# Last mLSTM head of a two-layer trunk: inputs used in place, two tiles split earlier, norm by token halves, root chains in PSUM

## Chip, cores and metric

One core of one Trainium2 chip runs the kernel. The metric is device time in microseconds (us), the median of several executions. TensorE is PE, VectorE DVE, ScalarE ACT, GpSimd POOL, and SyncE (SP) issues the DMAs.

## The reference

Two pre-norm residual layers over x (1024 tokens of 1024 features, float32). Layer 0 mixes tokens with an mLSTM of four heads, layer 1 with differential attention of eight heads. After each mixer comes a squared-ReLU MLP (4096 wide), and a last RMSNorm. For the change, the mLSTM matters. For each head it runs over chunks of 128 tokens with a carried state (c_in, n_in):

```python
num = einsum(p, v) + scale * einsum(q, c_in)
den = sum(p) + scale * einsum(q, n_in)
h = num / maximum(abs(den), exp(-m_t))
hs = rmsnorm(h, norm_g)                # over the head's 256 values
out = (sigmoid(o) * hs) @ w_out        # then h = x + out
```

## The kernel before, in words

**Tiling.** Features lie on the 128 partitions, tokens along the free axis, in two halves of 512 (HALF). A projection goes by panels of 128 output features; a panel is two half panels (one for each token half) of eight contraction tiles. Every float32 product is three matmuls, high by high, low by high, high by low, so operands are first split into a high and a low part. A half panel is 24 matmuls (L790 to L806) into one bank of `dps`; `half_done` counts them, and `evac` counts the halves that DVE has taken out of PSUM. Panels 1 to 24 are the mLSTM's input (six for each head: two of values, one of keys, one of queries, two of the output gate), panels 25 to 32 its output product. POOL splits the weight panels (`split`, L649), two slots in turn, a panel as soon as the panel before the last has left its slot; SP loads them in the same order.

**The start (L1008 to L1062).** The first RMSNorm's root is worked out by DVE (`norm`, L1690; `rsqrt`, L1677) from sums that PE makes, and goes back to PE, which broadcasts it (L843) after four tiles of panel 1. Then DVE and ACT work out the gates of all heads in one chain (L2086 to L2128, L1514 to L1527) while PE runs panels 1 to 4; DVE takes these out of PSUM between the gate steps (`mlstm_takes`, in the loop at L2115 ahead of chunks 3 and 6, and after it). PE transposes the gates (L1040) and goes on with panels 5 and 6.

**A head.** `mlstm_core` exists on PE (L1052), ACT (L1529) and DVE (L2164). DVE copies values, keys and queries from `m_next` to `m_cur` (L2167), so that the next head's panels can be written while this head runs. Then nine steps: PE transposes the chunk's keys and values (L1066, L1068) and multiplies keys by queries (L1069); ACT scales and copies them (L1543, L1544) and makes the decay (L1547, an exponential); DVE masks (L2180); PE forms the chunk's output and state (L1081 to L1085); ACT copies the output to `hn` and squares it (L1552, L1553); DVE carries the state (L2187, L2190). Behind the last chunk DVE works out the norm's factor for all eight chunks in 17 linked operations on 8 values a partition (L2198 to L2206 with `rsqrt`), scales `hn` (L2209), PE transposes it back (L1093), and DVE multiplies by gain and gate into `h` (L2218). In heads 0 to 2 PE fills all waits with the next head's panels (`feed`). In the last head (L1108) there is no such work; PE instead takes tiles 0 to 5 of output panel 25 (`early_tile`, L978), at the steps in `EARLY_AT`.

**Ahead of the output product.** POOL splits y tiles 0 to 5, which heads 0 to 2 have finished, from `h` into `one` (`split_early`, L692; L707 high, L715 low). `one` still holds the projection's input, so this waits for panel 24. Tiles 6 and 7, the last head's, are split by ACT and DVE (L1294, L1733). Then PE finishes panel 25 (`out_product`, L989): both halves' late tiles, then panel 26, then the rest in a loop. SP reloads the residual into `h` tile by tile (L535), and only then loads panels 27 on. DVE adds each half panel to `h` (`add_h`, L1717), ACT squares it and makes the MLP's first operand (`emit`, L1272, L1278), DVE adds the squares up (L1670) and makes the low part (L1673).

```python
            split(g, 1, (g + 1) // 2)          # POOL, g = 25
            split_early(layer)
            split(g + 1, 0, (g + 1) // 2)
            pairs(g + 2, g + 8)
```

## Time and profile before

| | us |
|---|---|
| median of 3 runs | 2360.54 (2359.26 to 2362.14) |
| the profiled execution, its own time | 2363.38 |
| its span, first to last instruction | 2361.6 |
| PE busy in the span | 2268.3 (96%) |
| DVE, ACT, POOL busy | 1587.0, 891.6, 871.2 |

The mean granted TensorE clock is 0.983 of full speed. The span is divided in the profile by engines (busy time), by stretches (windows with the granted clock) and by the chain of work that ended last. An engine that is busy on average 96% can still stand idle for long in one stage, so the rows below come from single stretches.

### The profile page before, as it was taken

To read this page: it belongs to the slowest core of one execution; us is meant where nothing else is said; L and a number is where in the kernel's file an instruction comes from. 1 tells how busy PE (TensorE), PEld (TensorE's weight loads), DVE (VectorE), ACT (ScalarE), POOL (GpSimd) and SP (SyncE) were. 2 spreads that over 40 slices of the span, in tenths; PEclk is the share of its full clock that TensorE was granted. 3 is DMA by queue.
4 is the path that set the end of the run, shared out by engine and by line. 5 is a ranking of instruction groups with operands and counts; after the bars stand their busy time and mean duration, and the time that the engine had idled before them with its cause. 6 is when DMAs were issued, how large, how long until landed. Compare 5 with 4: busy or idle time off the path is not lost.

```text
span 2361.6 us, 28659 instructions
## 1 busy us (share of the span) xinstructions
PE 2268.3 (96%) x10569; PEld 1877.0 (79%) x10569; DVE 1587.0 (67%) x1993; ACT 891.6 (38%) x1471; POOL 871.2 (37%) x666
## 2 busy tenths in 40 slices
PE   6999997899999999999899999987999999999998
PEld 5788886787888888888788888866878888888887
DVE  7734433569939759479466667775579759578396
ACT  3231122135334234345154444453145334343345
POOL 5434437310214233231566666656400233233320
PEclk9999998999999999999999999998999999999999
DMA  6111111346262451620422222212345442633601
GB/s 181 38 44 36 36 41 57 88 165 246 72 244 94 160 193 58 235 104 10 152 72 63 68 65 66 68 39 79 106 178 196 160 180 70 231 127 110 244 1 72
DMA packets 128834, 262.62 MB, mean 111 GB/s; under 512 B 7217, under 2 KB 81122, under 8 KB 121314
## 3 DMA queue, kind: packets, MB, share of 16 engines
q1 hardware_dynamic: 128290, 260.13, 32.6%
q8 instruction: 65, 1.06, 0.2%
q10 hardware_dynamic: 448, 1.18, 0.1%
q14 instruction: 31, 0.25, 0.0%
HBM read 202.56 MB, written 41.94 MB: 104 GB/s over the span
## 4 chain that ended last, share of the span: by engine, by line
PE 82%; DVE 8%; POOL 5%; ACT 2%; issue 2%; DMA 0%; ACTq 0%; SPq 0%; POOLq 0%; DVEq 0%
PE aps L938 10%; PE aps L940 10%; PE aps L942 10%; PE dps L820 6%; PE dps L822 6%; PE dps L821 6%; PE mps L940 3%; PE dps L940 3%; PE mps L942 3%; PE dps L942 3%; PE mps L938 3%; PE dps L938 3%; PE dps L802 3%; PE dps L804 3%; PE dps L803 3%; PE mps L1173 2%
## 5 line engine op out<-in xcount | busy, mean ns | idle before, releaser
L667 POOL TENSOR_TENSOR w_hi<-w_raw,ones 128x256 fp32r<-128x256 f32 (+1 forms) x124 | 167.2, 1370 | 397.7 <-PE dps L822 248.4
L820 PE MATMUL dps<-one_hi,w_hi 128*128 128x512 f32 x608 | 255.5, 420 | 0.8 <-POOL w_lo L672 0.8
L938 PE MATMUL aps<-b_ring,w_hi 128*128 128x512 f32 x640 | 249.9, 390 | 2.0 <-issue 2.0
L942 PE MATMUL aps<-b_ring,w_hi 128*128 128x512 f32 x640 | 249.1, 389 | 0.0
L940 PE MATMUL aps<-b_ring,w_lo 128*128 128x512 f32 x640 | 249.0, 389 | 0.0
L822 PE MATMUL dps<-one_lo,w_hi 128*128 128x512 f32 x608 | 239.1, 393 | 0.0
L821 PE MATMUL dps<-one_hi,w_lo 128*128 128x512 f32 x608 | 238.5, 392 | 0.0
L1776 DVE TENSOR_TENSOR b_ring<-h,b_ring 128x1024 fp32r<-128x1024 f32 x120 | 206.4, 1726 | 5.6 <-ACT b_ring L1362 5.6
L759 POOL TENSOR_TENSOR s_blk<-s_blk,a 128x1024 f32<-128x1024 f32 x24 | 68.6, 2859 | 377.9 <-DVE w_lo L1758 251.5
L672 POOL TENSOR_TENSOR w_lo<-w_raw,w_hi 128x256 fp32r<-128x256 f32 (+1 forms) x124 | 171.5, 1404 | 4.8
L802 PE MATMUL dps<-one_hi,w_hi 128*128 128x512 f32 x384 | 152.6, 397 | 9.0 <-POOL w_lo L672 4.2
L751 POOL TENSOR_TENSOR s_blk<-a,a22u 128x1024 f32<-128x1024 f32 x12 | 34.4, 2867 | 338.9 <-DMA a<-in_w_up 331.9
L938 PE MATMUL aps<-b_ring,a_hi 128*128 128x512 f32 x384 | 150.7, 392 | 5.6 <-DVE b_ring L1776 4.6
L803 PE MATMUL dps<-one_hi,w_lo 128*128 128x512 f32 x384 | 151.2, 394 | 0.0
L804 PE MATMUL dps<-one_lo,w_hi 128*128 128x512 f32 x384 | 151.0, 393 | 0.0
L940 PE MATMUL aps<-b_ring,a_lo 128*128 128x512 f32 x384 | 150.1, 391 | 0.0
L942 PE MATMUL aps<-b_ring,a_hi 128*128 128x512 f32 x384 | 150.0, 391 | 0.0
L938 PEld LDWEIGHTS aps<-b_ring,w_hi 128*128 128x128 f32 x640 | 120.1, 188 | 29.6 <-issue 4.9
L942 PEld LDWEIGHTS aps<-b_ring,w_hi 128*128 128x128 f32 x640 | 120.1, 188 | 25.0
L940 PEld LDWEIGHTS aps<-b_ring,w_lo 128*128 128x128 f32 x640 | 120.2, 188 | 24.7
L1362 ACT ACTIVATE b_ring<-h 128x1024 fp32r<-128x1024 f32 x112 | 116.4, 1048 | 49.9 <-DVE h L1811 34.9
L822 PEld LDWEIGHTS dps<-one_lo,w_hi 128*128 128x128 f32 x608 | 114.5, 188 | 25.6
(309 smaller groups left out, 5571.9 us busy)
## 6 DMA issues: line engine op xcount, KB each, us to landing
b_ring<-xs SPq DMA_DIRECT2D x42, 2048.0 KB, 7.9
xs<-b_ring SPq DMA_DIRECT2D x14, 2048.0 KB, 7.4
a<-in_w_up SPq DMA_DIRECT2D x16, 1024.0 KB, 5.4
a<-in_w_down SPq DMA_DIRECT2D x16, 1024.0 KB, 7.7
w_raw<-in_mlstm_w_in SPq DMA_DIRECT2D x24, 512.0 KB, 4.0
w_raw<-in_diff_w_in SPq DMA_DIRECT2D x24, 512.0 KB, 3.9
...
```

The lines of the kernel that those rows point to most:

```text
L667: last = nc.gpsimd.tensor_tensor(w_hi[:, slot, cut], w_raw[:, slot, cut], ones[:, :].unsqueeze(1).broadcast_to([P, piece, P]), ALU.mult)
L672: last = nc.gpsimd.tensor_tensor(w_lo[:, slot, cut], w_raw[:, slot, cut], w_hi[:, slot, cut].bitcast(f32), ALU.subtract)
L802: nc.tensor.matmul(dps[:, half], w_hi[:, slot, k], rh, start=(n == 0), stop=False)
L803: nc.tensor.matmul(dps[:, half], w_lo[:, slot, k], rh, start=False, stop=False)
L804: last = nc.tensor.matmul(dps[:, half], w_hi[:, slot, k], rl, start=False, stop=(n == NT - 1))
L820: nc.tensor.matmul(dps[:, half], w_hi[:, slot, k], rh, start=(k == 0), stop=False)
L821: nc.tensor.matmul(dps[:, half], w_lo[:, slot, k], rh, start=False, stop=False)
L822: last = nc.tensor.matmul(dps[:, half], w_hi[:, slot, k], rl, start=False, stop=(k == NT - 1))
L938: nc.tensor.matmul(to[:, n], wh, ring[:, 0, k], start=new and k == 0, stop=False, skip_group_check=not new)
L940: nc.tensor.matmul(to[:, n], wl, ring[:, 0, k], start=False, stop=False, skip_group_check=not new)
L942: last = nc.tensor.matmul(to[:, n], wh, ring[:, 1, k], start=False, stop=(k == 3), skip_group_check=not new)
L1776: last = nc.vector.tensor_tensor(lo, tiles_of(src, q), hi, ALU.subtract)
```

## The change

- **Inputs in place.** The last head reads `m_next` itself. `m_cur` is then free from the end of head 2 on; `b_ring[2]` is laid over it and holds the split y tiles 0 and 1, which POOL makes ahead of panel 25's split, once head 2's chunks are done. `EARLY_AT` moves two steps forward.
- **Order on ACT.** The last head's gate sigmoids come in two parts, the first as soon as 1.5 of the two gate panels are taken, the second after the first half of y is split; each chunk's decay is made a step earlier.
- **Norm by token halves.** DVE works out the factor of chunks 0 to 3 during steps 5 to 7, of chunks 4 to 7 behind the first half's take. PE transposes the first half, finishes panel 25's first half, runs the first half of panel 26 with the second half's transposes after its fourth tile, then panel 25's second half, then panel 26's. SP loads panels 27 and 28 between the reloads; POOL splits panel 27 only when panel 25's second half is done.
- **Roots.** All reciprocal roots take half the argument, in three rearranged Newton steps whose scratch lies in PSUM. A head's factor has 14 linked operations for 17; the squares go to SBUF. The floor is exp(-2m), compared with den squared.
- **Gates.** Three takes move within the loop over chunks.

```diff
-  EARLY_AT = [[3, 4, 5, 6, 7, 8], [3, 4, 5, 6, 7, 8, 8]]
+  EARLY_AT = [[1, 2, 3, 4, 5, 6], [3, 4, 5, 6, 7, 8, 8]]
+  IN_RING = [2, 0]
...
-  b_ring = [sb(f"b_ring{j}", [P, 2, 4, HALF], f32r) for j in range(3)]
+  rings = {j: sb(f"b_ring{j}", [P, 2, 4, HALF], f32r) for j in (0, 2, 1)}
+  b_ring = [rings[j] for j in range(3)]
+  def y_parts(layer):
+      def part(which):
+          def at(d, half):
+              return b_ring[2][:, which, 2 * d + half] if d < IN_RING[layer] else piece(one[which], d, half)
+          return at
+      return part(0), part(1)
...
+  if layer == 0 and t in (2, 6):
+      p = 2 + t // 6
+      load_panel(G_OUT[0] + p, (G_OUT[0] + p) % 2, tiles(w, p * P))
...
+      done = first_reloaded if t < IN_RING[layer] else reloaded[t >= EARLY[layer]]
+      sp.dma_start(h[:, t], hspill[:, t]).then_inc(done, 16)
+  with sp.Fori(2 if layer == 0 else 1, 4) as i:
...
+  def split_early(layer, start, end):
+      hi, lo = y_parts(layer)
+      if start == IN_RING[layer]:
+          pool.wait_ge(half_done, 2 * G_OUT[layer])
+          if layer == 1:
+              pool.wait_ge(on_ready, AH - 1)
+      elif start < end:
+          pool.wait_ge(p_ready, 8 * (MH - 1))
+      for t in range(start, end):
...
+  split_early(layer, 0, IN_RING[layer])
   split(g, 1, (g + 1) // 2)
-  split_early(layer)
+  split_early(layer, IN_RING[layer], EARLY[layer])
   split(g + 1, 0, (g + 1) // 2)
-  pairs(g + 2, g + 8)
+  if layer == 0:
+      pool.wait_ge(half_done, 2 * (g + 1) + 1)
+      split(g + 2, 1, (g + 3) // 2)
+      split(g + 3, 0, (g + 3) // 2)
+      pairs(g + 4, g + 8)
+  else:
+      pairs(g + 2, g + 8)
...
+  pe.wait_ge(evac, 2 * g + half - 1 if taken is None else taken)
...
+  def out_product(layer, between=None):
       g = G_OUT[layer]
-      for half in range(2):
-          for k in range(EARLY[layer], NT):
-              pe.wait_ge(hid_ready, HID_OUT[layer] + LATE[layer] * half + k - EARLY[layer] + 1)
-              last = out_tile(layer, half, k)
-          last.then_inc(half_done, 1)
-      panels(g, g % 2, 2, *one, skip=1)
+      y = y_parts(layer)
+      late_tiles(layer, 0)
+      if between is None:
+          late_tiles(layer, 1)
+          panels(g, g % 2, 2, *y, skip=1)
+      else:
+          half_panel(g + 1, (g + 1) % 2, 0, *y, hooks={3: between})
+          late_tiles(layer, 1)
+          half_panel(g + 1, (g + 1) % 2, 1, *y, taken=2 * g + 3)
       with pe.Fori(1, 4) as i:
-          panels(g + 2 * i, g % 2, 2, *one)
...
+  def last_y(half, j, to):
+      n = 2 * half + j + 1
+      pe.wait_ge(hy_ready, 2 * (MH - 1) + n)
+      for c in range(4):
+          last = nc.tensor.transpose(to[:, c * P:(c + 1) * P], hn[:, 4 * half + c, j * P:(j + 1) * P], ident[:, :])
+      last.then_inc(hy_done, 1)
+  def last_second_half():
+      last_y(1, 0, aps[:, 1])
+      pe.wait_ge(num_out, 8 * MH)
+      last_y(1, 1, aps[:, 2])
+  pe.wait_ge(evac, 2 * (G_MIX[0] + 6 * (MH - 1) + 4))
+  mlstm_chunks(MH - 1, (m_next[:, 2], m_next[:, 0:2], m_next[:, 3]), lambda n: None,
+               lambda s, half: early_tile(0, s, half))
+  last_y(0, 0, mps[:, 1])
+  last_y(0, 1, aps[:, 0])
+  out_product(0, last_second_half)
...
+  added = 2 * (g + d) + half + 1
+  if e == 1 and (d, half) == (0, 1):
+      added += 1
+  emit(e, d, half, 16 * e + 2 * d + half, evac, added)
...
-  nc.scalar.activation(g_out[32:32 + MH], g_afloor, ACT.Exp)
+  nc.scalar.activation(g_out[32:32 + MH], g_afloor, ACT.Exp, scale=2.0)
...
-              nc.scalar.activation(mps[:, 1, b * MV:(b + 1) * MV], aps[:, 2 + b, 0:MV], ACT.Square,
-                                   accum_out=small[:, 3, c:c + 1]).then_inc(num_out, 1)
-  with act.Fori(0, MH) as hd:
+              nc.scalar.activation(flat(relu[:, :, :])[:, b * MV:(b + 1) * MV], aps[:, 2 + b, 0:MV], ACT.Square,
+                                   scale=(0.5 / MV) ** 0.5, accum_out=small[:, 3, c:c + 1]).then_inc(num_out, 1)
+  def mlstm_last():
+      hd = MH - 1
+      g = G_MIX[0] + 6 * hd
+      act.wait_ge(evac, 2 * (g + 5) + 1)
+      nc.scalar.activation(mo[:, 0], mo[:, 0], ACT.Sigmoid)
+      nc.scalar.activation(mo[:, 1, 0:HALF], mo[:, 1, 0:HALF], ACT.Sigmoid).then_inc(sig_ready, 1)
+      act.wait_ge(nm_ready, hd + 1)
+      def decay(c):
+          nc.scalar.activation(em[:, c % 2], nm[:, c // 4, (c % 4) * P:(c % 4 + 1) * P], ACT.Exp,
+                               bias=cols[:, 0, c, hd:hd + 1]).then_inc(e_ready, 1)
+      decay(0)
...
+          if c >= 1:
+              act.wait_ge(p_ready, n)
+          decay(c + 1)
+  if s >= 1:
...
+  def last_sigmoid():
+      act.wait_ge(evac, 2 * G_OUT[0])
+      nc.scalar.activation(mo[:, 1, HALF:S], mo[:, 1, HALF:S], ACT.Sigmoid).then_inc(sig_ready, 1)
+  with act.Fori(0, MH - 1) as hd:
       mlstm_core(hd)
-  split_y(0)
+  mlstm_last()
+  split_y(0, between=last_sigmoid)
...
+  def rsqrt_seed(v, y):
+      ch.link(nc.vector.tensor_scalar(y.bitcast(i32), v.bitcast(i32), -0.5,
+                                      float(0x5F3759DF - 0x400000 - 0x80000000), ALU.mult, ALU.add))
+  def rsqrt_step(v, y, t):
+      ch.link(nc.vector.tensor_tensor(t, v, y, ALU.mult))
+      ch.link(nc.vector.tensor_tensor(t, t, y, ALU.mult))
+      return nc.vector.scalar_tensor_tensor(y, t, -1.5, y, ALU.add, ALU.mult)
+  def rsqrt_of_twice(v, y, t):
+      rsqrt_seed(v, y)
+      ch.link(rsqrt_step(v, y, t))
+      ch.link(rsqrt_step(v, y, t))
+      return rsqrt_step(v, y, t)
+  def scratch(bank, start, size=NB):
+      return [bank[:, start + 2 * j * NB:start + 2 * j * NB + size] for j in range(2)]
...
+  g, e = G_OUT[layer], 2 * layer + 1
+  if layer == 0:
+      add_h(g + 1, 1, 0, done=2 * g + 2)
+      emit(e, 0, 0, 16 * e)
+      add_h(g, 0, 1, done=2 * g + 3)
+      emit(e, 0, 1, 16 * e + 1)
+      emit(e, 1, 0, 16 * e + 2)
+      add_h(g + 1, 1, 1)
+      emit(e, 1, 1, 16 * e + 3)
...
   for c in range(NB):
-      if c in (3, 6):
-          mlstm_takes(0, 8 * (c // 3 + 2), 8 * (c // 3 + 3))
+      if c == 5:
+          mlstm_takes(0, 32, 40)
       ch.link(nc.vector.tensor_tensor_scan(out=g_m[:, chunk[c]], data0=g_g[:, chunk[c]],
...
   ch.link(nc.vector.tensor_tensor(mst[:, c + 1:c + 2], g_m[:, end], g_nb[:, end], ALU.subtract))
+  if c == 7:
+      mlstm_takes(0, 40, 48)
...
+  if c == 1:
+      mlstm_takes(0, 24, 32)
...
-  ch.link(nc.vector.scalar_tensor_tensor(small[:, 7], den, -1.0, den, ALU.mult, ALU.max))
-  ch.link(nc.vector.tensor_tensor(small[:, 7], small[:, 7],
-                                  cols[:, 1, :, ds(hd, 1)].rearrange("p a b -> p (a b)"), ALU.max))
-  ch.link(nc.vector.reciprocal(small[:, 8], small[:, 7]))
-  ch.link(nc.vector.tensor_tensor(small[:, 9], small[:, 8], small[:, 8], ALU.mult))
-  ch.link(nc.vector.tensor_tensor(small[:, 9], small[:, 9], small[:, 3], ALU.mult))
-  ch.link(nc.vector.tensor_scalar(small[:, 4], small[:, 9], 1.0 / MV, EPS, ALU.mult, ALU.add))
-  ch.link(rsqrt(small[:, 4], small[:, 10], small[:, 5]))
-  ch.link(nc.vector.tensor_tensor(small[:, 10], small[:, 10], small[:, 8], ALU.mult))
+  v, t = scratch(mps[:, 0], MV + 8)
+  ch.link(nc.vector.tensor_copy(v, den))
+  ch.link(nc.vector.tensor_tensor(v, v, den, ALU.mult))
+  ch.link(nc.vector.tensor_tensor(v, v, cols[:, 1, :, ds(hd, 1)].rearrange("p a b -> p (a b)"), ALU.max))
+  ch.link(nc.vector.scalar_tensor_tensor(v, v, 0.5 * EPS, small[:, 3], ALU.mult, ALU.add))
+  ch.link(rsqrt_of_twice(v, small[:, 10], t))
...
+  def root_parts(half):
+      cut = slice(4 * half, 4 * half + 4)
+      v, t = scratch(mps[:, 1 - half], 0, 4)
+      return v, small[:, 10, cut], t
+  def root_start(half):
+      cut = slice(4 * half, 4 * half + 4)
+      v, y, t = root_parts(half)
+      den, hd = hn[:, cut, MV], MH - 1
+      dve.wait_ge(num_out, 8 * hd + 4 * half + 4)
+      ch.link(nc.vector.tensor_copy(v, den))
+      ch.link(nc.vector.tensor_tensor(v, v, den, ALU.mult))
+      ch.link(nc.vector.tensor_tensor(v, v, cols[:, 1, cut, hd], ALU.max))
+      ch.link(nc.vector.scalar_tensor_tensor(v, v, 0.5 * EPS, small[:, 3, cut], ALU.mult, ALU.add))
+      rsqrt_seed(v, y)
+  def scale_last(half, j):
+      cut = slice(4 * half, 4 * half + 4)
+      part = hn[:, cut, j * P:(j + 1) * P]
+      nc.vector.tensor_tensor(part, part, small[:, 10, cut].unsqueeze(2).broadcast_to([P, 4, P]),
+                              ALU.mult).then_inc(hy_ready, 1)
+  def take_last(half, j, src):
+      cut, d = slice(half * HALF, (half + 1) * HALF), 2 * (MH - 1) + j
+      dve.wait_ge(hy_done, MH - 1 + 2 * half + j + 1)
+      dve.wait_ge(sig_ready, MH + (1 if (half, j) == (1, 1) else 0))
+      nc.vector.scalar_tensor_tensor(h[:, d, cut], src, mgain[:, d:d + 1], mo[:, j, cut],
+                                     ALU.mult, ALU.mult).then_inc(y_out, 1)
+  def mlstm_last():
+      hd = MH - 1
+      queries = m_next[:, 3]
+      dve.wait_ge(evac, 2 * (G_MIX[0] + 6 * hd + 4))
+      dve.wait_ge(nm_ready, hd + 1)
+      nc.vector.memset(acc[:, :, :], 0.0)
...
+      if c >= 1:
+          nc.vector.tensor_tensor(qs[:, b], queries[:, c * P:(c + 1) * P], scc, ALU.mult)
+      dve.wait_ge(e_ready, n + 1)
+      dve.wait_ge(v_ready, n + 1)
+      nc.vector.tensor_tensor(pm[:, b], em[:, b], aps[:, b, 3 * P:4 * P], ALU.mult).then_inc(p_ready, 1)
+      if s == 7:
+          scale_last(0, 0)
+      if s >= 1:
+          c, n, b = s - 1, 8 * hd + s - 1, (s - 1) % 2
+          dve.wait_ge(n_done, n + 1)
+          if c == 0:
+              nc.vector.tensor_copy(st[:, 1], mps[:, 0, 0:MV + 1]).then_inc(st_ready, 1)
+          else:
+              dve.wait_ge(st_ready, (NB - 1) * hd + c)
+              nc.vector.scalar_tensor_tensor(st[:, 1 - b], st[:, b],
+                                             sc[:, c // 4, (c % 4 + 1) * P - 1:(c % 4 + 1) * P],
+                                             mps[:, 0, 0:MV + 1], ALU.mult,
+                                             ALU.add).then_inc(st_ready, 1)
+      if s == 5:
+          root_start(0)
+          ch.link(rsqrt_step(*root_parts(0)))
+      elif s == 6:
+          ch.link(rsqrt_step(*root_parts(0)))
+          ch.link(rsqrt_step(*root_parts(0)))
+      elif s == 7:
+          scale_last(0, 1)
+  dve.wait_ge(spilled, 16)
+  take_last(0, 0, mps[:, 1])
+  take_last(0, 1, aps[:, 0])
+  root_start(1)
+  split_y(0, (0,))
+  for step in range(3):
+      ch.link(rsqrt_step(*root_parts(1)))
+  dve.wait_ge(first_reloaded, 16 * IN_RING[0])
+  add_h(G_OUT[0], 0, 0)
+  scale_last(1, 0)
+  scale_last(1, 1)
+  take_last(1, 0, aps[:, 1])
+  take_last(1, 1, aps[:, 2])
+  dve.wait_ge(y_out, 4 * MH)
+  split_y(0, (1,))
...
-  ch.link(nc.vector.tensor_scalar(small[:, 4], small[:, 3], 1.0 / (D // AH), EPS, ALU.mult,
-                                  ALU.add))
-  ch.link(rsqrt(small[:, 4], small[:, 2], small[:, 5]))
+  v, t = scratch(aps[:, 1], 0)
+  ch.link(nc.vector.tensor_scalar(v, small[:, 3], 0.5 / (D // AH), 0.5 * EPS, ALU.mult, ALU.add))
+  ch.link(rsqrt_of_twice(v, small[:, 2], t))
```

The rest of the diff passes the new arguments on (`mlstm_chunks` is the loop of `mlstm_core` on PE with its inputs named, `late_tiles` the inner loop shown as removed, `norm` and `norm_half` take their scratch from the bank of the sums) and has the counts of the new semaphore.

## Rows read from the trace of the kernel before

**Rows 1.** Windows: busy us (instructions) of PE, PEld, DVE, ACT, POOL; PEclk; DMA share; GB/s.
```profile
350.00:368.00 18.00, 18.00 (x89) 15.09 (x88) 7.58 (x13) 0.00 (x0) 6.59 (x3) 1.00 0.10 30
376.00:380.00 4.00, 2.91 (x9) 2.44 (x10) 1.82 (x5) 2.20 (x8) 4.00 (x7) 0.50 0.17 29
382.00:392.00 10.00, 10.00 (x52) 8.42 (x52) 4.33 (x10) 5.09 (x19) 9.92 (x15) 0.98 0.31 88
```

**Rows 2.** Chain of waits, 370 to 439: start us, us, what.
```profile
370.43 4.84 POOL one_hi L707 x4
375.34 2.82 POOL one_lo L715 x4
...
403.76 2.77 POOL one_lo L715 x4
...
414.61 1.24 DVE hn L2209
...
423.11 0.64 PE dps L974
...
438.36 0.23 PE dps L804
```

**Rows 3.** Timeline of POOL ahead of the last head: start, us, what, idle before.
```profile
349.44 2.36 POOL L672 TENSOR_TENSOR w_lo<-w_raw,w_hi 128x1024 fp32r<-128x1024 f32 x1
358.64 2.40 POOL L667 TENSOR_TENSOR w_hi<-w_raw,ones 128x1024 fp32r<-128x1024 f32 x1 [6.84 <-PE dps L822]
```

**Rows 4.** Timeline as the last head starts.
```profile
370.99 2.31 DVE L2167 COPY m_cur<-m_next 128x4096 f32<-128x4096 f32 x1
...
377.09 1.22 PE L1081 MATMUL aps<-vt,cb 128*128 128x257 f32 x2 [2.42 <-DVE cb L2180]
```

**Rows 5.** Timeline of one chunk step with its tile at hand.
```profile
385.71 0.27 PE L1066 MATMUL aps<-ident,m_cur 128*128 128x128 f32 x1
...
388.94 0.27 PE L1066 MATMUL aps<-ident,m_cur 128*128 128x128 f32 x1
```

**Rows 6.** Timeline of the norm and the last two tiles.
```profile
410.78 0.54 DVE L2198 SCALAR_TENSOR_TENSOR small<-hn 128x8 f32<-128x8 f32 x1 [7.04 <-ACT mps L1553]
...
421.05 1.15 ACT L1294 ACTIVATE one_hi<-h 128x512 fp32r<-128x512 f32 x2 [10.37 <-DVE h L2218]
...
422.36 2.50 DVE L1733 TENSOR_TENSOR one_lo<-h,one_hi 128x512 fp32r<-128x512 f32 x4
```

**Rows 7.** Timeline of DVE beside POOL in the output product, first POOL, then DVE.
```profile
433.00 2.41 POOL L667 TENSOR_TENSOR w_hi<-w_raw,ones 128x1024 fp32r<-128x1024 f32 x1 [21.70 <-DMA w_raw<-in_mlstm_w_out]
...
433.26 0.69 DVE L1721 TENSOR_TENSOR h<-h,dps 128x512 f32<-128x512 f32 x1 [1.92 <-PE dps L804]
434.64 1.30 DVE L1670 TENSOR_TENSOR acc<-acc,sq 128x512 f32<-128x512 f32 x1 [0.70 <-ACT sq L1272]
```

**Rows 8.** Timeline of the first norm: POOL, DVE, PE.
```profile
46.74 2.41 POOL L672 TENSOR_TENSOR w_lo<-w_raw,w_hi 128x1024 fp32r<-128x1024 f32 x1
...
46.92 2.25 DVE L1684 SCALAR_TENSOR_TENSOR small<-small 128x8 f32<-128x8 f32 x1
...
50.63 3.23 PE L843 MATMUL aps<-ident,rstd 128*128 128x128 f32 x16 [1.92 <-DVE rstd L1685]
```

**Rows 9.** Timeline of the gates: two PE waits; DVE beside POOL; ACT's last.
```profile
80.48 0.50 PE L802 MATMUL dps<-one_hi,w_hi 128*128 128x512 f32 x1 [1.64 <-DVE m_next L1714]
...
93.60 0.50 PE L802 MATMUL dps<-one_hi,w_hi 128*128 128x512 f32 x1 [1.91 <-DVE m_next L1714]
...
73.49 2.49 DVE L2124 TENSOR_SCALAR nm<-m_cur,mst 4x128 f32<-4x128 f32 x1
...
97.16 1.06 ACT L1527 ACTIVATE rows_hl<-m_cur 4x1024 fp32r<-4x1024 f32 x1
```

**Rows 10.** DVE groups by form, 1200 to 1600; tile m_cur, whole span.
```profile
L2278 DVE TENSOR_TENSOR aps<-aps,mask_qk 128x128 f32<-128x128 f32 x115 | 33.5, 291 | 18.9 <-PE aps L1127 18.6
...
L2178 DVE TENSOR_TENSOR cb<-m_cur,sq x28: 279/284/2451, 134.4 to 399.4; 128x128 f32<-128x128 f32 x28
```

More of the change, by code:

```diff
@@ L690, in pairs @@
                     split(start + 1 + 2 * i, 0, i + (start + 1) // 2)
-            def split_early(layer):
-                hi, lo = one
-                pool.wait_ge(half_done, 2 * G_OUT[layer])
-                if layer == 1:
-                    pool.wait_ge(on_ready, AH - 1)
-                for t in range(EARLY[layer]):
+            def split_early(layer, start, end):
[7 more added lines that the diff above has]
+                for t in range(start, end):
                     if layer == 0:
@@ L791, in _, with half_panel @@
         def _(pe):
-            def half_panel(g, slot, half, hi, lo, ready=None, base=0, hooks={}, order=range(NT)):
+            def half_panel(g, slot, half, hi, lo, ready=None, base=0, hooks={}, order=range(NT), taken=None):
                 if half == 0:
                     pe.wait_ge(w_split, g)
-                pe.wait_ge(evac, 2 * g + half - 1)
+                pe.wait_ge(evac, 2 * g + half - 1 if taken is None else taken)
                 for n, k in enumerate(order):
@@ L987, in early_tile, with late_tiles @@
                     out_tile(layer, half, k)
[L989 to L997 removed]
+            def late_tiles(layer, half):
+                for k in range(EARLY[layer], NT):
+                    pe.wait_ge(hid_ready, HID_OUT[layer] + LATE[layer] * half + k - EARLY[layer] + 1)
+                    last = out_tile(layer, half, k)
+                last.then_inc(half_done, 1)
+            def out_product(layer, between=None):
+                g = G_OUT[layer]
+                y = y_parts(layer)
[7 more added lines that the diff above has]
+                    half_panel(g + 1, (g + 1) % 2, 1, *y, taken=2 * g + 3)
                 with pe.Fori(1, 4) as i:
[L999 removed]
+                    panels(g + 2 * i, g % 2, 2, *y)
             pe.wait_ge(const_ok, 4)
@@ L1051, in broadcast_rows, with mlstm_chunks @@
                 last.then_inc(rb_done, 1)
-            def mlstm_core(hd, feed, early=lambda s, half: None):
-                feed(12)
-                pe.wait_ge(cur_ready, hd + 1)
+            def mlstm_chunks(hd, inputs, feed, early=lambda s, half: None):
+                keys, vals, queries = inputs
                 pe.wait_ge(nm_ready, hd + 1)
@@ L1088, in mlstm_core @@
                         early(s, 1)
+            def mlstm_core(hd, feed):
+                feed(12)
+                pe.wait_ge(cur_ready, hd + 1)
+                mlstm_chunks(hd, (mk_cur, mv_cur, mq_cur), feed)
                 for j in range(2):
@@ L1282, in _, with split_y @@
             ch = Chain(act, act_chain)
-            def split_y(layer):
+            def split_y(layer, between=None):
                 for half in range(2):
+                    if half == 1 and between is not None:
+                        between()
                     if layer == 0:
@@ L1338, in b_split @@
                 if unit == 0:
+                    if s == 2 and IN_RING[layer]:
+                        act.wait_ge(half_done, 2 * (G_OUT[layer] + NT))
                     t = {2: 0, 3: 1, 4: 2, 6: 3}.get(s)
@@ L1723, in add_h, with split_y @@
                                         ALU.add).then_inc(evac, 1)
-            def split_y(layer):
+            def split_y(layer, halves=(0, 1)):
                 hi, lo = one
-                for half in range(2):
+                for half in halves:
                     for t in range(EARLY[layer], NT):
@@ L1737, in out_product @@
             def out_product(layer):
-                nc.vector.memset(acc[:, :, :], 0.0)
-                for d in range(NT):
+                g, e = G_OUT[layer], 2 * layer + 1
[9 more added lines that the diff above has]
+                    nc.vector.memset(acc[:, :, :], 0.0)
+                for d in range(2 if layer == 0 else 0, NT):
                     late = d >= EARLY[layer]
-                    dve.wait_ge(reloaded[late], 16 * sum((LATE if late else EARLY)[:layer + 1]))
+                    done = sum(LATE[:layer + 1]) if late else sum(EARLY[:layer + 1]) - sum(IN_RING[:layer + 1])
+                    dve.wait_ge(reloaded[late], 16 * done)
                     for half in range(2):
@@ L2237, in _ @@
+            mlstm_last()
             out_product(0)
```

76 lines of the change are left out of this document (41 added, 35 removed).

## The prediction

> **What bounds the kernel now.** I read the windows first. Before the last head PE has no gap: 18.00 us busy of 18.00 at a granted clock of 1.00 [rows 1]. Then the chain of waits: PE leaves the path at 370.43, POOL holds it with six y tiles until 403.76 + 2.77 = 406.5, DVE's norm follows (hn scaled at 414.61), and only at 423.11 does PE start on the last two tiles of panel 25; panel 26 ends at 438.36 + 0.23 = 438.6 [rows 2]. PE's own work from 370.2 to there is about 38 us: 8 chunks of 1.8 (the step of [rows 5] less two half tiles), 12 half tiles of 0.68 (three matmuls of 0.227), 16 transposes 1.8, two late tiles in both halves 2.7, panel 26 10.9. The other 30 us are waits and matmuls at half clock. PE waits in a second place, the start: 1.92 us for the first norm [rows 8], 1.64 and 1.91 for takes between the gate steps [rows 9]. A faster DVE elsewhere is worth nothing.
>
> **The last head, step by step** (times on the trace's clock, the start's gain left out).
>
> *Early tiles.* POOL is idle from 349.44 + 2.36 = 351.8 for 6.84 us and then splits panel 25 from 358.64 [rows 3]. A tile costs (403.76 - 375.34) / 5 = 5.68 us [rows 2]. Tiles 0 and 1 now run from 351.8 to 363.2; panel 25's split, moved behind them, needs 2.40 + 2.36 and ends at 368.0, 5 us later than before, but its first user comes after 370.2. The other four tiles still wait for panel 24 at 370.43: 370.43 + 22.7 = 393.1, where 406.5 stood. 11.4 of these 13.4 us are the two tiles; 2.0 are the first high part, 4.84 today beside the m_cur copy, 2.82 otherwise [rows 2, 4].
>
> *Chunks.* Without the copy (370.99, 2.31) and with the decay made ahead, the first chunk's output starts at about 372.5 instead of 377.09 [rows 4]. That is only cover: a step with its tile at hand takes 388.94 - 385.71 = 3.23 us [rows 5], so PE catches up with POOL at tile 3 and waits for each tile until 393.1. Then one step, 3.2, to 396.3. Chunks 6 and 7 have no tiles; their products are 1.3 and 0.9, and between them lie DVE's state and, new in this step, one scaling of hn (two SBUF inputs, up to one wait for POOL, which is splitting panel 26): about 4.5, to 400.8. The first half's root stands in steps 5 and 6, in which PE waits for POOL, and costs nothing; without that cover it would cost its 14 operations, about 3 us.
>
> *First half of y.* Eight transposes 0.9 and two takes overlapping them: 402.8 (a take 0.69, as the PSUM add of [rows 7]). Behind the takes DVE starts the second root, five operations, 1.0; an operation costs (414.61 - 410.78) / 17 = 0.22 with its wait [rows 2, 6]. ACT makes two high parts meanwhile, 1.15 together; DVE's first low part ends at 404.5 (2.50 for four [rows 6]). Two late tiles at half clock, as they run today, 2.6: 407.1. One add, 0.69 and two hand-overs: 408.1.
>
> *Panel 26 between.* Its first half is 24 x 0.227 = 5.4, with the second half's eight transposes, 0.9, inside: 414.5. Takes, high and low parts of the second half (3.9 us from the transposes, after 4 of 8 tiles) lie beside the last 12 matmuls, so PE finds them ready: 1.4, to 415.9. Then comes PE's new wait for the add of panel 25's second half, with one add and one sum queued ahead of it on DVE: 416.9; second half 5.4, to 422.4, and 0.2 for the pipe. Against 438.6 this is **16.0 us**.
>
> *What is late next.* POOL's split of panel 27 now waits for panel 25's second half (415.9) and takes 2.41 and about as much again [rows 7], to 421.2, 1.2 us before PE wants it. SP loads panels 27 and 28 between the reloads, behind splits that end at 368.0 and 398, long before use; the reloads queued behind them wait for later y tiles anyway. The gate's second sigmoid lies on ACT between the two splits of y, done near 406, wanted at 412. From panel 27 on the order is the old one, so the gain stays.
>
> Bounds of this part: full clock in the late tiles and no POOL wait, 18.5 gained; half clock in chunks 6 and 7, the transposes and half of panel 26's first half, 10.5.
>
> **The start.** *Root.* A DVE operation with two SBUF inputs waits out POOL's instruction: 2.25 us at 46.92 inside POOL's 46.74 to 49.15 [rows 8]. An add with one operand in PSUM takes 0.69 beside a busy POOL, a sum of two SBUF tiles 1.30 [rows 7]. With v and t in PSUM no root step has two SBUF inputs, so about 2.1 of the 2.25 go: the root, ready at 50.6, is there at 48.5, before PE asks (50.63 - 1.92 = 48.7). With the wait goes the low clock behind it (16 transposes in 3.23, half of that at full clock [rows 8]): the gate chain starts 1.9 + 1.6 = 3.5 earlier, panel 1 ends 3.9 earlier.
>
> *Takes.* The two waits of 1.64 and 1.91 go, since two of the takes now fall where DVE waits for POOL (2.49 for a 4x128 operation [rows 9]), and a take reads PSUM and can run there. PE would reach the gate transposes at 93.60 + 5.7 - 3.9 - 3.5 = 91.9 instead of 99.3. ACT's last gate operation ends at 97.16 + 1.06 = 98.2 today [rows 9] and, 3.5 for the norm and about 0.9 for the takes earlier, at 93.8. So DVE and ACT become the bound there: 99.3 - 93.8 = 5.5. POOL's splits move with PE, and DVE may meet one more POOL instruction (2.4): 3.1. I take 4.5, nearer the first; bounds 0 (as many waits as the norm and the takes save) and 7.4 (PE's limit). From there PE has no gap until 370, so it carries.
>
> **Elsewhere.** Three fewer operations in heads 0 to 2 lie under PE's feed (18.00 of 18.00 [rows 1]); without it they would give 0.6 a head. The other norms have 11 operations as before: 0. Is an operand in PSUM dearer? The mask add reads and writes PSUM in 291 ns, an SBUF product of the same 128x128 takes 284 [rows 10]: 7 ns on each operation, nothing.
>
> The Trainium skill, "VectorE: DVE Perf Modes" (The TRN2 errata), puts a PSUM source at 120 cycles of fixed cost against 58 from SBUF: by it a chain of 11 would be an estimated 0.7 us longer, and the whole sum some 4 us smaller.
>
> **Sum.** 16.0 + 4.5 = 20.5 us off the profiled execution's 2363.38 (span 2361.6): 2342.9. The median of the runs is 2.84 lower, so 2340.0. A measurement of this kernel can tell about 0.2%, 4.7 us, from no change.
>
> **Rivals.**
> *A. The start gives nothing*: DVE's gate chain meets POOL in other places and gives back what norm and takes save. For: one 4x128 operation of that chain stands 2.49 today [rows 9], so two more such waits do it. Against: the PSUM add of [rows 7]. Only 16.0 remain: 2344.5.
> *B. Operands in PSUM are dearer.* If each of some 65 root operations on the path (the other norms, the last attention head, the second root) took a third more than its 0.22, 4.5 us: 2344.5. Against: [rows 10].
> *C. Slower: PE stays at 1.2 GHz.* After its wait at 370 PE worked at a granted clock of 0.50 [rows 1]. The new order has many short waits (about 2.5 at tiles 4 and 5, 2 before the last chunk, 2.8 before the late tiles, 1.0 twice). If the clock never comes back, the 38 us of work cost 76, and with some 8 of serial waits PE ends panel 26 near 454, 15.5 later than now; less 4.5: 2371.5. It decides once 20.5 us of work run at half rate beyond what the sum has. Against: 0.98 from 382 to 392, where PE is fed [rows 1].
>
> **Numbers.** My sum 0.72, A 0.14, B 0.10, C 0.04. The range takes in A, B and the bounds: 2333.5 (18.5 and 7.4, and a little) to 2349.5 (10.5 and a tenth of the start). Faster by over 0.2%: 0.94; within it 0.03, from A together with the upper bound and B; slower 0.03, from C.
>
> **What would show it.** Right: in the chain of waits the last early tile's low part starts near 390, less the start's gain; no m_cur copy in the last head; PE's wait ahead of the first broadcast gone and one of 1 to 2 us at the gate transposes in its place. Wrong: root operations over 0.25 us apart; a granted clock near 0.5 for over 10 us between 390 and 425; panel 27 waiting for POOL; over 5 us between the last chunk and the late tiles.

## The result, and the profile after

The changed kernel takes 2350.49 us in the median of 4 runs (2346.15 to 2352.85), the kernel before 2361.18 (4 runs); ratio 0.9953, interval 0.994 to 0.9966. The forecast was 2340.0, its range ended at 2349.5: the sign was right, the size was not. Over all series below the kernel before has 74 runs with a mean of 2362.2 and the changed kernel 14 with 2349.3: 12.9 us less (two standard errors: 1.5), where 20.5 were forecast.

The profiled execution of the changed kernel took 2349.09 (span 2346.9; PE busy 2265.0, 97%; mean granted clock 0.985).

**Last head.** The timeline of POOL in the changed kernel:

```profile
351.68 2.81 POOL L726 TENSOR_TENSOR b_ring<-h,ones 128x256 fp32r<-128x256 f32 x4
...
371.06 2.85 POOL L726 TENSOR_TENSOR one_hi<-h,ones 128x256 fp32r<-128x256 f32 x4 [3.13 <-PE dps L848]
...
391.06 2.79 POOL L734 TENSOR_TENSOR one_lo<-h,one_hi 128x256 fp32r<-128x256 f32 x4
393.81 2.38 POOL L684 TENSOR_TENSOR w_hi<-w_raw,ones 128x1024 fp32r<-128x1024 f32 x1
...
419.58 2.72 POOL L689 TENSOR_TENSOR w_lo<-w_raw,w_hi 128x1024 fp32r<-128x1024 f32 x1
```

and its chain of waits (start, us, what):

```profile
399.97 0.60 DVE hn L2386
400.57 1.30 issue
...
405.20 0.68 PE dps L1000
...
408.15 0.70 DVE h L1838
408.98 0.47 PE dps L828
...
414.64 1.29 DVE one_lo L1850 x2
...
417.82 0.50 PE dps L828
```

The stage begins 0.63 later than before (371.06 against 370.43 in [rows 2]). Less 0.63, POOL's last early tile ends at 393.2 (forecast 393.1), the add of panel 25's first half at 408.2 (408.1), the second half of panel 26 starts at 417.2 (416.9). POOL has panel 27 split at 422.30, and PE takes it up without a wait at 423.39. What the prediction named as signs of being right is there (the last low part starts at 391.06, no m_cur copy in the last head), and none of the signs of being wrong. Further on, the MLP's first product on PE, changed kernel and then the kernel before:

```profile
488.67 0.39 PE L964 MATMUL aps<-b_ring,a_hi 128*128 128x512 f32 x1
```
```profile
503.74 0.39 PE L938 MATMUL aps<-b_ring,a_hi 128*128 128x512 f32 x1
```

From POOL's first tile in `one` to there: 488.67 - 371.06 = 117.61 after, 503.74 - 370.43 = 133.31 before. In this pair of traces the last head alone gave 15.7.

**Start.** That the stage begins later is the start's doing: from PE's gate transposes to POOL's first tile in `one` it is 271.25 before (99.18 to 370.43) and 271.33 after (99.73 to 371.06). DVE and PE in the changed kernel, which answer to [rows 8] and [rows 9], and ACT's last gate operation:

```profile
45.11 3.41 PE L854 MATMUL mps<-ones,acc 128*128 128x1 f32 x16
48.63 0.17 DVE L1808 TENSOR_SCALAR mps<-mps 128x8 f32<-128x8 f32 x1 [2.59 <-PE mps L854]
...
50.69 0.17 DVE L1792 SCALAR_TENSOR_TENSOR rstd<-mps,rstd 128x8 f32<-128x8 f32 x1
53.64 2.02 PE L869 MATMUL aps<-ident,rstd 128*128 128x128 f32 x16
55.70 0.69 DVE L1812 COPY rstd_bc<-aps 128x512 f32<-128x512 f32 x1 [4.85 <-PE aps L869]
...
92.50 0.50 PE L828 MATMUL dps<-one_hi,w_hi 128*128 128x512 f32 x1 [1.43 <-DVE m_next L1831]
...
98.62 1.05 ACT L1592 ACTIVATE rows_hl<-m_cur 4x1024 fp32r<-4x1024 f32 x1
99.73 1.09 PE L1076 MATMUL aps<-ident,m_cur 128*128 128x128 f32 x8 [1.49 <-ACT rows_hl L1592]
```

The root takes (50.69 + 0.17) - 48.63 = 2.23 for eleven operations and waits for POOL nowhere, though POOL's split ran from 47.90 to 50.26. But PE starts the broadcast only at 53.64, 2.8 after the root. It ran at half clock, 1.2 GHz, as the windows show (the column behind POOL's is the granted clock), first the changed kernel, then the one before:

```profile
40.00:44.00 4.00, 3.26 (x7) 2.16 (x8) 2.99 (x3) 0.00 (x0) 1.78 (x2) 0.52 0.32 123
44.00:48.00 4.00, 4.00 (x19) 3.71 (x17) 1.37 (x2) 0.00 (x0) 2.46 (x2) 0.50 0.94 401
48.00:52.00 4.00, 4.00 (x12) 3.23 (x13) 1.88 (x11) 0.00 (x0) 2.25 (x1) 0.50 0.95 393
52.00:56.00 4.00, 4.00 (x24) 3.53 (x23) 0.30 (x1) 0.00 (x0) 0.00 (x0) 0.78 0.84 242
```
```profile
44.00:48.00 4.00, 4.00 (x27) 3.59 (x26) 2.64 (x5) 0.00 (x0) 3.62 (x2) 1.00 1.26 524
48.00:52.00 4.00, 2.08 (x13) 1.62 (x12) 2.34 (x8) 0.00 (x0) 1.15 (x1) 0.91 0.94 393
52.00:56.00 4.00, 4.00 (x18) 3.54 (x18) 2.06 (x4) 0.00 (x0) 0.00 (x0) 0.67 0.80 230
```

**Layer 1**, which the forecast set at nothing. POOL in the kernel before, then in the changed one:

```profile
1555.72 2.39 POOL L667 TENSOR_TENSOR w_hi<-w_raw,ones 128x1024 fp32r<-128x1024 f32 x1
1558.19 3.11 POOL L672 TENSOR_TENSOR w_lo<-w_raw,w_hi 128x1024 fp32r<-128x1024 f32 x1
1580.42 2.84 POOL L707 TENSOR_TENSOR one_hi<-h,ones 128x256 fp32r<-128x256 f32 x4 [19.12 <-issue]
```
```profile
1562.61 2.35 POOL L684 TENSOR_TENSOR w_hi<-w_raw,ones 128x1024 fp32r<-128x1024 f32 x1 [22.12 <-issue]
1565.04 2.35 POOL L689 TENSOR_TENSOR w_lo<-w_raw,w_hi 128x1024 fp32r<-128x1024 f32 x1
1567.34 2.97 POOL L726 TENSOR_TENSOR one_hi<-h,ones 128x256 fp32r<-128x256 f32 x4
```

Before, the output panel is split at 1555.72, then POOL waits until seven of the eight attention heads are normed (`on_ready`) and starts the tiles at once. Now the panel's split stands behind the wait, and the tiles start 1567.34 - 1562.61 = 4.73 after it. In the diff this is the first of the two calls of `split_early`: in layer 1 `IN_RING` is 0, its loop is empty, but `start == IN_RING[layer]` holds, so it still waits, ahead of the panel's split. These tiles are what PE needs; its wait for the last of them, before, after:

```profile
1623.83 0.80 PE L974 MATMUL dps<-one_hi,w_hi 128*128 128x512 f32 x1 [5.58 <-POOL one_lo L715]
```
```profile
1610.82 0.80 PE L1000 MATMUL dps<-one_hi,w_hi 128*128 128x512 f32 x1 [5.58 <-POOL one_lo L734]
```

From the end of POOL's wait to this matmul: 43.41 before, 48.21 after. In the spans of this pair the loss does not show: from the MLP's first product to the end it is 1857.9 before (2361.6 - 503.74) and 1858.2 after (2346.9 - 488.67). That is luck, since a second execution of the kernel before takes 1853.7 there.

### The profile page after: what moved, and what is told of

Same layout as the page of the kernel before. It is cut to its first block, busy times and chain, and to the rows that moved or that the text cites. A ratio compares the mean times of both kernels' runs of the same rounds, so it can differ in the third digit from the quotient of the medians.

```text
span 2346.9 us, 28635 instructions
## 1 busy us (share of the span) xinstructions
PE 2265.0 (97%) x10569; PEld 1874.2 (80%) x10569; DVE 1581.2 (67%) x1996; ACT 893.1 (38%) x1475; POOL 864.9 (37%) x666
## 4 chain that ended last, share of the span: by engine, by line
PE 70%; DVE 6%; POOL 3%; ACT 2%; issue 2%; DMA 0%; ACTq 0%; SPq 0%; DVEq 0%; POOLq 0%
PE aps L964 10%; PE aps L968 10%; PE aps L966 10%; PE mps L968 3%; PE dps L968 3%; PE mps L966 3%; PE dps L964 3%; PE dps L966 3%; PE mps L964 3%; PE dps L846 3%; PE dps L848 3%; PE dps L847 3%; PE dps L828 2%; PE dps L829 2%; PE dps L830 2%; PE mps L1232 2%
## 5 line engine op out<-in xcount | busy, mean ns | idle before, releaser
L846 PE MATMUL dps<-one_hi,w_hi 128*128 128x512 f32 x608 | 254.8, 419 | 1.8 <-POOL w_lo L689 1.8
L848 PE MATMUL dps<-one_lo,w_hi 128*128 128x512 f32 x608 | 238.7, 393 | 0.0
L847 PE MATMUL dps<-one_hi,w_lo 128*128 128x512 f32 x608 | 237.9, 391 | 0.0
L828 PE MATMUL dps<-one_hi,w_hi 128*128 128x512 f32 x356 | 142.0, 399 | 5.7 <-POOL w_lo L689 2.9
L964 PEld LDWEIGHTS aps<-b_ring,w_hi 128*128 128x128 f32 x640 | 120.1, 188 | 29.4 <-issue 4.9
L830 PE MATMUL dps<-one_lo,w_hi 128*128 128x512 f32 x356 | 140.8, 395 | 0.0
L829 PE MATMUL dps<-one_hi,w_lo 128*128 128x512 f32 x356 | 140.6, 395 | 0.0
L968 PEld LDWEIGHTS aps<-b_ring,w_hi 128*128 128x128 f32 x640 | 120.1, 188 | 25.0
```

The costliest lines, as they stand in the source:

```text
L828: nc.tensor.matmul(dps[:, half], w_hi[:, slot, k], rh, start=(n == 0), stop=False)
L829: nc.tensor.matmul(dps[:, half], w_lo[:, slot, k], rh, start=False, stop=False)
L830: last = nc.tensor.matmul(dps[:, half], w_hi[:, slot, k], rl, start=False, stop=(n == NT - 1))
L846: nc.tensor.matmul(dps[:, half], w_hi[:, slot, k], rh, start=(k == 0), stop=False)
L847: nc.tensor.matmul(dps[:, half], w_lo[:, slot, k], rh, start=False, stop=False)
L848: last = nc.tensor.matmul(dps[:, half], w_hi[:, slot, k], rl, start=False, stop=(k == NT - 1))
```

## The experiments

The theories: **T**, the start is worth what PE's clock leaves of it; **L**, POOL's order in layer 1 costs what its panel split takes. Their rivals are **A** (the start gives nothing, whatever the clock) and that layer 1's order is hidden. Each row below has one trace. The marks that it gave, in us: the copy of the broadcast (c), PE's gate transposes (g), POOL's first tile in `one` to the MLP's first product (h), end of POOL's wait in layer 1 to PE's last early tile (l).

| kernel | median (before: mean), runs | c | g | h | l |
|---|---|---|---|---|---|
| before | 2362.2, 74 | 53.90 | 99.18 | 133.3 | 43.4 |
| look_before | 2357.0, 1 | 52.27 | 97.06 | 133.2 | 43.6 |
| l1_before | 2365.66, 11 | 53.83 | 98.76 | 133.3 | 48.3 |
| start_alone | 2359.11, 11 | 51.65 | 95.64 | 134.1 | 43.6 |
| fill_before | 2361.31, 12 | 52.85 | 97.64 | 133.8 | 43.6 |
| fill_norm | 2359.34, 10 | 50.60 | 96.99 | 134.4 | 43.4 |
| fill_start | 2356.76, 11 | 50.90 | 94.87 | 134.2 | 43.4 |
| changed | 2350.49, 4 | 55.70 | 99.73 | 117.6 | 48.2 |
| again | 2350.02, 5 | 53.65 | 97.65 | 119.1 | 48.3 |
| again2 | 2349.33, 5 | 50.18 | 94.18 | 118.0 | 48.3 |
| rest_alone | 2348.21, 5 | 52.55 | 97.34 | 116.8 | 48.4 |
| l1fix | 2343.14, 5 | 51.75 | 95.74 | 118.0 | 43.6 |
| l1fix2 | 2347.02, 6 | 50.34 | 94.35 | 120.3 | 43.4 |
| hook | 2343.00, 5 | 51.23 | 95.88 | 117.9 | 43.5 |
| fill | 2340.39, 4 | 50.72 | 94.74 | 117.0 | 43.5 |
| whole_norm | 2346.07, 4 | 50.10 | 94.11 | 120.1 | 43.4 |

(tiles_late moves the mark that h begins with; it is told below.)

**1. The changed kernel again** (again, again2), no edit.

> The changed kernel once more. The prediction took 4.5 us for the start and nothing for layer 1. In the first trace the gain at the end of panel 26 was 15.2 us, of which the start gave -0.6; so the last head gave what was forecast and the start nothing. Theory T: the start is worth something only where PE's granted clock does not fall during the gate product (it stood at 0.50 from 40 to 53 us in that trace), so the runs spread by 5 to 7 us, and a run with a higher mean clock is a shorter one: 2346 to 2353, median about 2350. Rival A (the gate chain gives back what norm and takes save, whatever the clock): the start's gain stays near 0 in every trace, also in one with full clock from 40 to 50.

> The changed kernel, beside l1fix2 on the same chip. 2350 median again; 11 to 12.5 us under the kernel before.

Its 14 runs lie between 2344.68 and 2352.85, those of before, with look_before, between 2357.0 and 2366.8. The start differs from trace to trace with the place of the low clock: g is 99.73, 97.65 and 94.18. So A does not hold for every execution; T stands so far.

**2. The start alone and the rest alone.** start_alone is the kernel before with

```diff
-  ch.link(nc.vector.tensor_scalar(small[:, 0], sums[:, 0, 0:NB], 1.0 / D, EPS, ALU.mult, ALU.add))
-  rsqrt(small[:, 0], rstd[:, :], small[:, 1]).then_inc(rstd_ready, 1)
+  v, t = scratch(sums[:, 0], 2 * NB)
+  ch.link(nc.vector.tensor_scalar(v, sums[:, 0, 0:NB], 0.5 / D, 0.5 * EPS, ALU.mult, ALU.add))
+  rsqrt_of_twice(v, rstd[:, :], t).then_inc(rstd_ready, 1)
```

for the first norm, and the moved takes; rest_alone is the changed kernel with `v, t = small[:, 0], small[:, 1]` there and the takes back.

> The kernel before with two parts of the change only: the first norm's root in PSUM, and the three moved takes. As predicted: 4.5 us less than before (2356.7 where before has 2361.2). Theory T: between 0 and 4 us less, about 2359, and the runs spread more than those of before. Rival A: the same as before within 1 us.

> The changed kernel with the start put back: the first norm's scratch in SBUF (its steps keep their new order), the takes at their old places. As predicted: 4.5 us more than the changed kernel. Theory T: about 2 us more. Rival A: the same within 1 us. Its gain on the kernel before is that of the last head (about 15.5 by the first trace) less what layer 1 loses.

start_alone: ratio 0.9986 (0.9977 to 0.9995), in the means 3.5 us less (two standard errors: 1.4). rest_alone, with a mean of 2349.0 over 5 runs, is no slower than the changed kernel's 2349.3 over 14 (0.3 less; 1.9). So T's size is met in the first and that of A in the second; by times alone the start is worth between 0 and 3.5. The traces: g is 98.1 in the mean of the four without the start's part (before, look_before, l1_before, rest_alone) and 95.9 in that of the eight with it and nothing else altered there (start_alone, changed, again, again2, l1fix, l1fix2, whole_norm and tiles_late, 95.79): 2.2 us (two standard errors: 1.7). Of these eight, g is 94.1 to 94.4 in the three in which the granted clock stays at 1.00 from 36 to 56 (again2, l1fix2, whole_norm), and 95.6 to 99.7 in the five in which it falls there. That is T.

**3. The clock held at the start.** fill adds, on l1fix (below), work for PE in its waits for low parts; fill_before, fill_norm and fill_start add the same to the kernel before, alone, with the root in PSUM, and with root and takes:

```diff
+  for _ in range(5):
+      nc.tensor.transpose(mps[:, 0, P:2 * P], ident[:, :], ident[:, :])
```

> The kernel of l1fix with 80 transposes of the identity added on PE, five behind each half of each of the eight tiles of the gate product, into unused columns of the bank that later holds the sums (their results are not used). In the traces so far the granted clock is 0.50 for 3.4 to 13 us somewhere between 38 and 54 us, after about 0.7 us of wait for a low part in each 1.7 us; the four tiles of panel 1 then take 5.3 us where they take 2.7 at full clock, and the first broadcast starts 2 us after the root is there. Theory T: with these gaps filled the clock stays at 1.00, the broadcast starts about 48 and its copy by 49, and the whole is 2 to 4 us under l1fix (about 2340). Rival (the clock falls whatever PE is fed there): no change or up to 1 us more.

> The kernel before with the 80 transposes of fill and nothing else: the clock at the start held without the change. PE then does the four tiles at full clock, by 47 to 48.5, waits about 2 us for the root, which waits for POOL, and starts the broadcast at 50.4. Theory T: the copy of the broadcast at 52.5 if the clock stays up behind that wait and at 54 if it falls there; PE starts the gate transposes at 97.5 to 99; 0 to 2 us under the kernel before. Rival (the filling alone is what fill gained over l1fix, with or without the change): 2.7 us under.

> The kernel of start_alone (root in PSUM and moved takes) with the same 80 transposes. The prediction's 4.5 us stand on a clock that does not fall: with it held, PE starts the gate transposes near 94.5 as in fill, 3 to 4.5 us ahead of fill_before, and the whole is as much shorter. Rival A (the start gives nothing): within 1 us of fill_before.

> The kernel of fill_before with the root in PSUM and the takes at their old places. Every trace so far has about 44 us from the copy of the broadcast to ACT's last gate operation, with the takes old or new, so the moved takes shorten nothing on DVE; with the old ones PE comes 1.0 us after ACT, with the new ones it waits for ACT. Theory: PE starts the gate transposes 1 us later than in fill_start; 1 us more in the whole. The prediction took about 0.9 for the takes on DVE's chain as well: then 2 us more.

> The kernel before once more, one look: where the granted clock falls at the start in another execution of it. Theory T: again a spell at 0.50 of at least 3 us between 36 and 55, not at the same place as before; 2361 within 3 us.

In all four filled kernels the granted clock is 1.00 from 20 to 56. Windows of fill, beside those of the changed kernel above:

```profile
40.00:44.00 4.00, 3.95 (x26) 3.17 (x25) 3.54 (x4) 0.00 (x0) 2.28 (x3) 1.00 0.34 131
44.00:48.00 4.00, 4.00 (x29) 3.66 (x28) 2.09 (x10) 0.00 (x0) 3.92 (x2) 1.00 0.93 393
48.00:52.00 4.00, 4.00 (x27) 3.58 (x27) 1.62 (x4) 0.00 (x0) 0.79 (x1) 1.00 0.92 389
```

What the start does under a held clock is read from the broadcast on PE, fill_before and then fill_start:

```profile
50.77 2.05 PE L843 MATMUL aps<-ident,rstd 128*128 128x128 f32 x16 [1.57 <-DVE rstd L1688]
```
```profile
48.92 1.95 PE L843 MATMUL aps<-ident,rstd 128*128 128x128 f32 x16
```

The wait is gone, and g falls from 97.64 to 94.87, 2.8 us; the times fall by 4.6 in the medians, 3.8 (two standard errors: 1.8) in the means. fill_norm, with the takes at their old places, lies between the two. Its mark g is no measure of the takes, since PE's clock fell once between 88 and 96 in that trace; but c to the end of ACT's last gate operation is 43.8 to 44.0 in all filled traces and 44.3 and 44.0 in those of before and after. So the takes shortened nothing on that chain: behind the scans four of DVE's gate steps stand beside POOL's splits for up to 2.5 us, where they otherwise take 0.15 to 0.28, with the old places as with the new ones. What they saved is that PE comes 1.0 us after ACT with the old places (98.22 and 99.18 before) and waits for ACT with the new ones. The times put fill_norm 2.0 (1.9) above fill_start in the means, which does not tell the theory's 1 from the prediction's 2.

fill_before alone gains nothing that can be told (0.9994, 0.9985 to 1.0003), as T has it; the interval would still allow the rival's 2.7, but its g, 97.64, is within those of the unfilled kernels without the start's part (97.06 to 99.18). fill is 5.1 us (two standard errors: 2.5) under the two series of l1fix, and T expected 2 to 4; but its start is only 1.0 ahead of l1fix's in one trace and 0.4 behind l1fix2's. Why its four runs are that much lower stays open. look_before fell to half clock between 44 and 48, not behind its wait: the place changes in the kernel before too. Its time, 2357.0, is 4 under the 2361 expected.

**4. Broadcast a tile earlier** (hook): `hooks={2: ...}` for `hooks={3: ...}` at the first panel.

> The kernel of l1fix with the first norm's broadcast after three tiles of panel 1 for four. In its trace the root ends at 47.8 and PE starts the broadcast at 49.76, since the four tiles ran at half clock. Theory T: the broadcast starts 1.3 us earlier, about 48.4, and the gate chain behind it (44 us from the copy of the broadcast to ACT's last gate operation in every trace so far) ends as much earlier; 1 us less than l1fix. Rival: the low clock only moves into the broadcast, 0.

g is 95.88 against 95.74, so there is no gain at the gates, as the rival has it, but not by its way. The windows from 36 to 52 are those of l1fix, the broadcast is as fast (2.01 for 1.95), and its copy comes 0.5 earlier (51.23 for 51.75). The gate chain behind it loses this again: its eight scans on DVE take 6.19 for 5.51, beside a split that POOL begins no earlier (60.13 for 59.97). That is A's way, in one trace. The median is 2343.00, against 2343.14 and 2347.02 of l1fix; in the means it is 2.9 (2.8) under both series, which g does not explain.

**5. Layer 1.** l1fix is the changed kernel with

```diff
   def split_early(layer, start, end):
+      if start == end:
+          return
```

and l1_before puts the two waits (`half_done`, `on_ready`) ahead of the panel's split in layer 1 of the kernel before.

> The changed kernel, in which POOL's part for the early tiles ahead of the panel split is left out where it has no tiles (layer 1). In the trace of the changed kernel POOL splits layer 1's output panel only at 1562.61, behind the wait for the last attention head, and its first tile starts at 1567.34, 4.73 later; in the kernel before that panel was split at 1555.72, ahead of the wait. Theory L: POOL's tiles bound PE there (waits of up to 5.58 for them), so 3 to 4.7 us less than the changed kernel, about 2346.5. Rival: PE's other waits there (2.94 for the head norm, 2.23 for a late tile's low part) take the place, 0 to 1 us.

> The kernel before with one thing of the change added: in layer 1, POOL splits the output product's first panel behind the wait for the last attention head, not ahead of it. Theory L (this order is what the change costs in layer 1): POOL's first early tile starts 4.7 us later behind its wait, and 3 to 4.7 us more than the kernel before. Rival (other waits take the place): within 1 us of before.

> l1fix once more beside the changed kernel. By theory L 4 to 5 us under it; the 6.9 of the first pair of medians would then have held some 2 us of luck with the clock.

POOL in l1fix, then in l1_before:

```profile
1537.10 2.41 POOL L684 TENSOR_TENSOR w_hi<-w_raw,ones 128x1024 fp32r<-128x1024 f32 x1
1539.59 3.10 POOL L689 TENSOR_TENSOR w_lo<-w_raw,w_hi 128x1024 fp32r<-128x1024 f32 x1
1561.84 2.84 POOL L728 TENSOR_TENSOR one_hi<-h,ones 128x256 fp32r<-128x256 f32 x4 [19.14 <-issue]
```
```profile
1577.36 2.35 POOL L667 TENSOR_TENSOR w_hi<-w_raw,ones 128x1024 fp32r<-128x1024 f32 x1 [22.05 <-issue]
1579.78 2.36 POOL L672 TENSOR_TENSOR w_lo<-w_raw,w_hi 128x1024 fp32r<-128x1024 f32 x1
1582.10 2.97 POOL L707 TENSOR_TENSOR one_hi<-h,ones 128x256 fp32r<-128x256 f32 x4
```

L holds in both directions: l is 43.4 to 43.6 in all twelve traces with the panel split ahead of the wait and 48.2 to 48.4 in all five with it behind, 4.8 us apart. In the times the order costs the kernel before 3.2 us (means; two standard errors: 1.0), and its removal gives the changed kernel 3.7 (2.5); the first pair of medians, 6.9, held luck. Counted from the MLP's first product, which lies ahead of the wait, to the same matmul the two groups are 3.7 (1.4) apart, and from there to the end of the program 5.1 (2.0). So the loss is clear by every measure; whether it is 3 or 5 us was not settled.

**6. Parts of the last head**, both on l1fix. tiles_late puts POOL's first two tiles behind the panel's split and the wait for panel 24, and PE's steps back:

```diff
-  EARLY_AT = [[1, 2, 3, 4, 5, 6], [3, 4, 5, 6, 7, 8, 8]]
+  EARLY_AT = [[3, 4, 5, 6, 7, 8], [3, 4, 5, 6, 7, 8, 8]]
...
-  split_early(layer, 0, IN_RING[layer])
   split(g, 1, (g + 1) // 2)
+  if layer == 0:
+      pool.wait_ge(half_done, 2 * G_OUT[0])
+  split_early(layer, 0, IN_RING[layer])
```

whole_norm works out the factor behind the last chunk and runs panel 25 in one piece (PE's part is shown; DVE, ACT and POOL follow it):

```diff
+  last_second_half()
-  out_product(0, last_second_half)
+  out_product(0)
```

> The kernel of l1fix with the two early tiles of layer 0 back behind POOL's panel split and the wait for panel 24, and PE's steps for the six tiles back at 3 to 8 (they still lie in the ring, and the inputs are still used in place). The prediction: POOL's tiles end 11.4 us later, about 406 on the scale of before, and of this some 6 us are on the path, since chunks 6 and 7 are done by then: 5 to 7 us more than l1fix. Rival: all 11.4 are on the path (the transposes wait for the tiles): 11 us more.

> The kernel of l1fix with the last head's norm in one piece behind the last chunk, all sixteen transposes and the second sigmoid ahead of the output product, and panel 25's halves one after the other as before (no half of panel 26 between). Root of 14 operations at 0.205 about 2.9, then 8.5 us from the first scaled part to the late tiles as in the kernel before, then 2.7 and 10.9: panel 26 ends 3 to 5 us later than in l1fix; 3 to 5 us more. Rival: the halves only change the order of the same waits, 0 to 1 us.

tiles_late: the chain of waits has POOL's last tile at 398.89, then

```profile
399.36 8.28 issue
...
410.96 0.55 PE dps L1004
```

that is, the first late tile, at 402.24 in l1fix, starts at 410.96, 8.7 later at an equal start (g 95.79 against 95.74). Behind it PE works at half clock (0.50 from 412 to 416, where l1fix has 1.00), and the MLP's first product comes at 495.96 for 485.03, 10.9 later, which is the rival's size. This execution, 2354.91, is the slowest of its four, though. The median is 2351.36 against 2343.14 and 2347.02 of l1fix, in the means 6.4 (3.0) more, which is the theory's size. whole_norm: h is 120.1 against 118.0 in l1fix and 120.3 in l1fix2, and in the times it cannot be told from l1fix (mean 2345.8 against 2345.6). So the two early tiles carry 6 to 11 us of the last head's 15.7; that the order by halves is worth anything is not shown.

## Why the forecast was too high

**Last head, 16.0: right.** h is 133.7 in the mean of seven traces with the old head and 118.1 in eight with the new one (whole_norm and tiles_late left out): 15.7 (two standard errors: 0.9). The three marks given above came within 0.4 of the forecast.

**Start, 4.5: mis-sized, 2.2 (1.7) by the traces.** The root's own step held: 2.23 us, where it took 4.64 before (45.94 to 50.58, the 2.25 of [rows 8] among them); PE's wait for it is gone, and 1.49 stand at the gate transposes, as the forecast had it. Two terms behind it failed. "With the wait goes the low clock behind it", 1.6: it did not go, it fell elsewhere. PE waits ten times for a low part in the gate product (8.8 us in all before), and in the traces without filling, of either kernel, the clock falls in the gate product, in the four tiles of panel 1 or behind the wait. Where it falls in the tiles, they take 5.3 us (48.38 to 53.64 after) for 2.9 before (45.69 to 48.56), and the root is there before PE. The two takes' 0.9 on DVE's chain were 0.35 in the first trace (43.97 against 44.32), and 0 in others. The profiled execution of before, from which 4.5 was reckoned, was also the latest of the four traces without the start's part at the gates (99.18 against a mean of 98.1). With the clock held, the start gave 2.8 by the traces: 1.95 up to the copy of the broadcast (52.85 and 50.90), about the forecast's 1.9 for the wait, and the rest where PE no longer comes after ACT. The times put it at 3.8 (1.8).

**"Elsewhere", 0: wrong, 4.8 lost by the traces.** The forecast followed the new call of `split_early` in layer 0 and not in layer 1, where it has no tiles but does wait. That was readable in the diff; and the trace of before, had its layer 1 been read, showed POOL idle 19.12 ahead of the tiles, with the split already done.

The sum by the traces: 15.7 + 2.2 - 4.8 = 13.1, where the runs show 12.9 (1.5). That they meet so closely is in part luck, given the 1.7 on the start's term and the 3.2 to 3.7 that the times give for layer 1. With the order of layer 1 mended, l1fix lies 16.7 (2.1) under before; with the filling the median is 2340.39, ratio 0.9913 (0.9898 to 0.9929), the fastest version run here. That it meets the 2340.0 of the forecast proves nothing for it: the forecast was for the kernel without these two edits.

**Rivals.** A, the start at 0, had the nearest time with B's (2344.5), but its reason (the gate chain meets POOL elsewhere) covers only the takes. B, dearer PSUM operands: root operations stand (50.69 - 48.63) / 10 = 0.206 apart in PSUM; in SBUF before they stood 0.200 apart ((50.41 - 49.21) / 6). The Trainium skill, "VectorE: DVE Perf Modes" (The TRN2 errata), has 120 cycles against 58, by the forecast's estimate 0.7 us a chain; measured are 0.06, so here the measurement decides. Nor does the rest of the program show a cost: from the MLP's first product to the end, with the panel in layer 1 split ahead of the wait, six traces with the later norms' new roots take 0.7 (2.0) more than six without, where B has most of its 4.5. C: after its wait the clock came back; the changed kernel's windows have 0.67 from 404 to 408, 0.90 from there to 412, and 1.00 from 412 to 424.
